# Early modulation of a diffusion block: nine weight tiles on TensorE and seven on VectorE, instead of twelve and four

### Which function is being tuned?

```python
def rms_norm(x, g):
    xf = x.astype(jnp.float32)
    y = xf * lax.rsqrt(jnp.mean(xf * xf, axis=-1, keepdims=True) + EPS)
    return (y * g.astype(jnp.float32)).astype(x.dtype)

def adaln(cond, w, b):
    m = jax.nn.silu(cond) @ w + b
    return jnp.split(m, 3, axis=-1)              # shift, scale, gate

def modulate(h, shift, scale):
    return h * (1 + scale) + shift

# layer 0 of the first block
shift, scale, gate = adaln(c, ada_w[0], ada_b[0])
h = modulate(rms_norm(x, norm_g[0]), shift[:, None], scale[:, None])
shift_c, scale_c, gate_c = adaln(c_ctx, ada_w[0], ada_b[0])
hc = modulate(rms_norm(ctx, norm_g[0]), shift_c, scale_c)
p = h @ w_in                                     # na_ssd_w_in, and so on
pc = hc @ w_in[:, base:]
...
```

### What does the change do?

VectorE takes seven tiles, in three places (w[3] and parts of yT and hT that are free by then), TensorE nine; one of them is the last quarter of block 2, whose other three are VectorE's, and the last tile comes in w[3]. The first tile of TensorE is loaded ahead of the tokens, in two halves, and c and c_ctx are loaded first as one small tile; the other small parameters come after the tokens. ScalarE alone copies the turned tokens and takes the squares' sums from the token rows with an accumulating activation; VectorE spreads them over a diagonal for TensorE. The scales are added up before TensorE's last tile, the shifts after it. The first query tile is loaded in two halves, and the save of the x columns moves behind the third weight load.

```diff
--- before.py
+++ after.py
...
     prm = L(4, P)
     sil, sil_e = L(32), L(32)
     xrow = L(4, D)
-    arow = L(2, 4 * TILE)
-    eacc = L(2, 4 * TILE)
+    eaccs = {2: L(2, 4 * TILE), 3: L(2, 4 * TILE)}
+    crow, squares_of_rows, one_zero = L(P), L(4), L(4)
     L = Lay(work, WORK)
     qraw, qhat = L(2, T), L(2, T)
@@ -288,9 +289,15 @@
-    EARLY = 4
+    EARLY_PE = [(2, 3)] + [(b, q) for b in range(2) for q in range(4)]
+    EARLY_DVE = [(3, q) for q in range(4)] + [(2, q) for q in range(3)]
+    EARLY_SLOT = [0, 1, 2, 0, 1, 2, 1, 2, 3]
+    EARLY_PLACE = [0, 1, 2, 0, 1, 2, 1]
...
+    def early_columns(b, q, chunks=range(4)):
+        return w_ada[0][:, 4 * q + chunks[0]:4 * q + chunks[-1] + 1, b * 4 * TILE:(b + 1) * 4 * TILE]
+    arow = [hT[0:2, EIGHT + 4 * n:EIGHT + 4 * n + 4, T:2 * T] for n in range(2)]
+    early_places = [w3.rearrange("p (a b) -> p a b", a=4),
+                    yT[:, 0:DC, :].rearrange("p a b -> p (a b)").rearrange("p (a b) -> p a b", a=4),
+                    hT[:, :, 0:T]]
     XC = lambda a, k: hT[:, EIGHT * k:EIGHT * (k + 1), a * T:(a + 1) * T]
...
+    xt_pe, xt_act = sem("xt_pe"), sem("xt_act")
...
@@ -438,10 +454,17 @@
                 wait(gp, late_taken, 8 * i + c - 1)
                 gp.dma_start(aring[:, c % 2, :, :], src).then_inc(late_in[c % 2], 16)
-        for t in range(4):
-            wait(gp, early_taken, t)
-            gp.dma_start(w3.rearrange("p (a b) -> p a b", a=4), w_ada[0][:, 4 * t:4 * t + 4, 12 * TILE:16 * TILE]).then_inc(
-                early_in, 16)
+        for t, (b, q) in enumerate(EARLY_DVE):
+            place = EARLY_PLACE[t]
+            earlier = [m for m in range(t) if EARLY_PLACE[m] == place]
+            if earlier:
+                gp.wait_ge(early_taken, earlier[-1] + 1)
+            if place < 2:
+                gp.dma_start(early_places[place], early_columns(b, q)).then_inc(early_v[place], 16)
+            else:
+                for kc in range(4):
+                    gp.dma_start(hT[:, 4 * kc:4 * kc + 4, 0:T], early_columns(b, q, (kc,)).rearrange(
+                        "p a (b c) -> p (a b) c", c=T)).then_inc(early_v[place], 16)
         gp.wait_ge(x_saved, 16)
         gp.wait_ge(norm_mul, DC)
         iterations(gp, 8, late_chunks)
@@ -449,7 +472,9 @@
     @block.sync
     def _(sp):
-        sp.dma_start(cst[:, :], ins["consts"]).then_inc(consts_in, 16)
+        sp.dma_start(IDENT, ins["consts"][:, 0:P]).then_inc(c_in, 16)
+        for k, src in enumerate((ins["c"][0], ins["c_ctx"])):
+            sp.dma_start(crow[16 * k:16 * k + 16, :], src.rearrange("(a b) -> a b", b=P)).then_inc(c_in, 16)
         def early(q):
             return w[q][:, :, :].rearrange("p a b -> p (a b)").rearrange("p (a b) -> p a b", a=4)
@@ -462,13 +487,20 @@
             return start + i * TILE if isinstance(i, int) else sp.snap(i * TILE + start)
-        for u in range(12):
-            wait(sp, ada_used, u - 2)
-            sp.dma_start(early(u % 3), w_ada[0][:, 4 * (u % 4):4 * (u % 4) + 4, (u // 4) * 4 * TILE:(u // 4 + 1) * 4 * TILE]
-                         ).then_inc(w_loaded[u % 3], 16)
-        sp.wait_ge(xt_dve, DC // 2)
-        sp.wait_ge(xt_act, DC // 2)
-        sp.dma_start(x_scratch, xT[:, :, :].rearrange("p a b -> p (a b)")).then_inc(x_saved, 16)
+        for t, (b, q) in enumerate(EARLY_PE[:8]):
+            earlier = [m for m in range(t) if EARLY_SLOT[m] == EARLY_SLOT[t]]
+            if earlier:
+                sp.wait_ge(ada_used, earlier[-1] + 1)
+            if t == 0:
+                sp.dma_start(early(0)[:, 0:2, :], early_columns(b, q, (0, 1))).then_inc(early_half, 16)
+                sp.dma_start(early(0)[:, 2:4, :], early_columns(b, q, (2, 3))).then_inc(w_loaded[0], 16)
+            else:
+                sp.dma_start(early(EARLY_SLOT[t]), early_columns(b, q)).then_inc(w_loaded[EARLY_SLOT[t]], 16)
+        sp.wait_ge(early_taken, 4)
+        b, q = EARLY_PE[8]
+        sp.dma_start(early(3)[:, 0:2, :], early_columns(b, q, (0, 1))).then_inc(early_half, 16)
+        sp.dma_start(early(3)[:, 2:4, :], early_columns(b, q, (2, 3))).then_inc(w_loaded[3], 16)
         def slot_free(phase, i, s):
...
             if n < 3:
-                sp.wait_ge(ada_used, 10 + n)
+                sp.wait_ge(ada_used, (4, 7, 8)[n])
             else:
                 sp.wait_ge(acc_full, na_filled(n - 3))
             at = (COL_Q, COL_GATE, COL_K, COL_V)[n % 4] + (n // 4) * TILE
-            load(na_slot(n), w_in[:, :, at:at + TILE])
+            if n == 0:
+                sp.dma_start(w[0][:, 0:EIGHT, :], w_in[:, 0:EIGHT, at:at + TILE]).then_inc(q_half, 16)
+                sp.dma_start(w[0][:, EIGHT:DC, :], w_in[:, EIGHT:DC, at:at + TILE]).then_inc(w_loaded[0], 16)
+            else:
+                load(na_slot(n), w_in[:, :, at:at + TILE])
+            if n == 2:
+                sp.wait_ge(xt_act, EIGHT)
+                sp.dma_start(x_scratch, xT[:, :, :].rearrange("p a b -> p (a b)")).then_inc(x_saved, 16)
             if n % 4 == 1 and n > 4:
                 na_biases(n // 4 - 1)
         na_biases(7)
@@ -610,16 +649,21 @@
             return last
-        pe.wait_ge(consts_in, 16)
-        pe.wait_ge(c_in, 64)
-        tr(bank[2][:, 0:P], prm[:, 0, :]).then_inc(cols_pe, 1)
-        def x_turned(kc):
-            wait(pe, xt_dve if kc % 2 == 0 else xt_act, kc // 2)
-            for tb in range(4):
-                last = tr(bank[1 if kc % 2 == 0 else 5][:, tb * P:(tb + 1) * P], xrow[:, tb, kc * P:(kc + 1) * P])
-            last.then_inc(xt_pe, 1)
+        pe.wait_ge(c_in, 48)
+        tr(bank[2][:, 0:32], crow[0:32, :], 32).then_inc(cols_pe, 1)
+        def rows_turned(k):
+            pe.wait_ge((x_in, ctx_in)[k], 32)
+            for m in range(EIGHT):
+                n = EIGHT * k + m
+                wait(pe, xt_act, n - 1)
+                for c in range(2):
+                    for tb in range(2):
+                        last = tr(bank[(1, 5)[n % 2]][:, (2 * c + tb) * P:(2 * c + tb + 1) * P],
+                                  xrow[:, 2 * k + tb, (2 * m + c) * P:(2 * m + c + 1) * P])
+                last.then_inc(xt_pe, 1)
         def norm_sums(n, width):
             pe.wait_ge(norm_sum, n + 1)
@@ -633,47 +677,73 @@
         pe.wait_ge(c_silu, 1)
         pair = sil.rearrange("p (a b) -> p b a", a=2)
-        def early_turn(b):
-            pe.wait_ge(ada_row, 2 * b + 2)
-            for ch in range(8):
-                last = mm(bank[0][:, b * 16 + ch * 2:b * 16 + ch * 2 + 2], arow[0:2, b % 2, ch * P:(ch + 1) * P],
-                          IDENT[0:2, 0:2])
-            last.then_inc(ada_turned, 1)
-        for u in range(12):
-            b, q, s = u // 4, u % 4, u % 3
-            rows_of = (bank[3][:, :], bank[4][:, :]) if b % 2 == 0 else (wide[:, 0:512], wide[:, 512:1024])
-            if q == 0:
-                wait(pe, ada_row, 2 * (b - 1))
-            pe.wait_ge(w_loaded[s], 16 * (u // 3 + 1))
+        def early_place(b, ch):
+            at = (b % 2) * 16 + ch * 2
+            return bank[0 if b < 2 else 3][:, at:at + 2]
+        def early_tile(t):
+            b, q = EARLY_PE[t]
+            s = EARLY_SLOT[t]
+            if t in (0, 8):
+                pe.wait_ge(early_half, 16 if t == 0 else 32)
+            else:
+                pe.wait_ge(w_loaded[s], 16 * (1 + EARLY_SLOT[:t].count(s)))
             tile = w[s][:, :, :].rearrange("p a b -> p (a b)").rearrange("p (a b) -> p a b", a=4)
             for kc in range(4):
+                if t in (0, 8) and kc == 2:
+                    pe.wait_ge(w_loaded[s], 16)
                 for half in range(2):
-                    last = mm(rows_of[half][0:2, :], pair[:, 4 * q + kc, :],
-                              tile[:, kc, half * 512:(half + 1) * 512], q + kc == 0, q + kc == 6)
+                    last = mm(wide[0:2, half * 512:(half + 1) * 512], pair[:, 4 * q + kc, :],
+                              tile[:, kc, half * 512:(half + 1) * 512], t in (0, 1, 5) and kc == 0, t in (0, 4, 8) and kc == 3)
             last.then_inc(ada_used, 1)
-            if u == 5:
-                pe.wait_ge(x_in, 64)
-                for kc in range(DC):
-                    x_turned(kc)
-            if u == 6:
-                early_turn(0)
-                pe.wait_ge(params_in, 16 * 17)
-                for n in range(1, 4):
-                    last = tr(bank[2][:, n * P:(n + 1) * P], prm[:, n, :])
-                last.then_inc(cols_pe, 1)
-            if u == 10:
-                early_turn(1)
+        def early_turn(n, b):
+            pe.wait_ge(ada_row, 2 * n + 2)
+            for ch in range(8):
+                row = arow[n % 2][:, ch // 2, (ch % 2) * P:(ch % 2 + 1) * P]
+                last = mm(early_place(b, ch), row, IDENT[0:2, 0:2], n < 2 and ch == 0, n == 2 and ch == 7, True)
+            return last
+        def early_sums(b):
+            for ch in range(8):
+                for k in range(2):
```

(197 more changed lines are left out.)

### Where does the old version spend its time?

One profiled execution on the slowest core, in us unless ns is written; L12 is line 12 of the kernel. 1 busy time (PEld: TensorE's weight loads), 2 busy tenths in 40 slices (PEclk: granted clock), 3 DMA queues, 4 the chain that ended last, 5 costly groups with the idle time before them and its releaser, 6 DMA issues. The chain is left out here.

```text
span 2711.8 us, 45920 instructions
## 1 busy us (share of the span) xinstructions
PE 2670.9 (98%) x19376; PEld 2409.5 (89%) x19376; DVE 1667.5 (61%) x2875; ACT 467.1 (17%) x918; POOL 51.3 (2%) x72
## 2 busy tenths in 40 slices
PE   6999999999999999999999999999999999999999
PEld 1399999999997877777778999999999999999999
DVE  3686767776675566666655536556566655555643
ACT  0231211121111222222220002111111111121211
POOL 0000000000000000000000000000000000000000
PEclk9999999999999999999999999999999999999999
DMA  9855755575545333333354455555554554455542
GB/s 387 306 166 198 228 179 182 187 243 169 187 152 183 115 113 113 112 112 112 112 201 154 149 164 171 171 163 177 156 180 159 155 156 146 144 150 158 162 136 82
DMA packets 381819, 453.86 MB, mean 167 GB/s; under 512 B 20596, under 2 KB 351848, under 8 KB 380648
## 3 DMA queue, kind: packets, MB, share of 16 engines
q1 hardware_dynamic: 351520, 356.69, 42.8%
q0 software_dynamic: 19520, 75.50, 7.7%
q10 hardware_dynamic: 10632, 19.51, 1.9%
HBM read 443.49 MB, written 8.19 MB: 167 GB/s over the span
## 5 line engine op out<-in xcount | busy, mean ns | idle before, releaser
L583 PE MATMUL bank<-hT,w 128*128 128x128 f32 (+2 forms) x6240 | 898.1, 302 | 6.1 <-ACT hT L1295 4.6
L583 PEld LDWEIGHTS bank<-hT,w 128*128 128x128 f32 x6240 | 786.7, 193 | 100.0 <-issue 85.4
L583 PE MATMUL bank<-yT,w 128*128 128x128 f32 (+1 forms) x3776 | 526.3, 299 | 1.0 <-DVE yT L2228 1.0
L583 PEld LDWEIGHTS bank<-yT,w 128*128 128x128 f32 x3776 | 493.2, 192 | 22.8 <-DVE yT L2228 1.2
L1295 ACT ACTIVATE work<-bank 128x512 f32<-128x512 f32 (+3 forms) x294 | 151.5, 522 | 1264.1 <-PE bank L583 1212.1
L583 PE MATMUL bank<-hT,work 128*128 128x128 f32 x2672 | 316.8, 275 | 0.0
L583 PEld LDWEIGHTS bank<-hT,work 128*128 128x128 f32 x2672 | 307.5, 192 | 0.0
L583 PEld LDWEIGHTS bank<-w,hT 128*128 128x128 f32 x1792 | 245.0, 191 | 19.3 <-issue 5.7
L583 PE MATMUL bank<-w,hT 128*128 128x128 f32 (+2 forms) x1792 | 261.4, 305 | 0.0
L1295 ACT ACTIVATE work<-work 128x512 f32<-128x512 f32 (+3 forms) x299 | 168.3, 569 | 276.1 <-DVE work L2078 156.3
L1923 DVE SCALAR_TENSOR_TENSOR work<-xT,silc,work 128x512 f32<-128x512 f32 x240 | 180.3, 751 | 33.5 <-DMA xT<-in_ada_w 26.7
(11 more groups left out here) (219 smaller groups left out, 2432.4 us busy)
## 6 DMA issues: line engine op xcount, KB each, us to landing
w<-in_na_ssd_w_in SPq DMA_DIRECT2D x48, 2048.0 KB, 11.4
xT<-in_ada_w POOLq DMA_DIRECT2D x64, 1024.0 KB, 8.6
w<-in_sc_w_in SPq DMA_DIRECT2D x32, 2048.0 KB, 10.2
w<-in_w_in SPq DMA_DIRECT2D x32, 2048.0 KB, 9.9
w<-in_na_ssd_w_out SPq DMA_DIRECT2D x16, 2048.0 KB, 9.5
w<-in_ada_w SPq DMA_DIRECT2D x12, 2048.0 KB, 12.0
w<-in_na_ssd_w_in SPq DMA_DIRECT2D x16, 1024.0 KB, 8.7
w<-in_sc_w_out SPq DMA_DIRECT2D x8, 2048.0 KB, 8.3
```

Of the source, the lines that this page charges most:

```text
L583: return nc.tensor.matmul(dst, lhsT, rhs, start=start, stop=stop, skip_group_check=free)
```

### How fast was the old version?

| | before |
|---|---|
| runs, median (lowest to highest) | 2716.08 us (2714.85 to 2718.82) |
| the profiled execution's own time | 2714.01 us |
| its span | 2711.8 us |
| TensorE matmul busy | 2670.9 us, 98% |
| VectorE busy | 1667.5 us, 61% |
| ScalarE busy | 467.1 us, 17% |
| DMA | 453.86 MB, mean 167 GB/s |
| mean granted clock of TensorE | 0.995 of full speed |

### What was predicted before the run?

TensorE's chain bounds the start: tokens near 27 us, tiles 55, turned tokens 12, small matmuls 14, waits 6 make 114 us; with the last rows, first projection near 118 us instead of 133.39. Predicted 2700 us, range 2692 to 2712 us.

### Did it help?

New time over old: 0.998, so close to no change.

| | before | after |
|---|---|---|
| median (lowest to highest), 20 runs each | 2715.86 us (2713.58 to 2718.82) | 2710.69 us (2707.49 to 2714.18) |
| ratio, 95% interval | | 0.998 (0.9973 to 0.9986) |
| span of the profiled execution | 2711.8 us | 2709.0 us |
| first projection begins | 133.39 us | 129.57 us |
| from there to the end of the span | 2578.4 us | 2579.4 us |

The kernel became 5.2 us faster by the medians, a third of the 15 to 16 us that were forecast. From the first projection to the end it takes the same in the profiled execution of every kernel of this study (2578.1 to 2579.8 us), so the start of that projection tells where a gain or loss comes from; it came 3.8 us sooner.

What follows compares the result with a forecast made beforehand.

Steps and rivals of the forecast that it cites:

- Direction and place: Whole kernel: TensorE sets the end, the first projection starts 15 to 16 us sooner, and nothing behind it grows.
- VectorE: Before the first projection: VectorE's seven tiles take 70 us, start near 15 us and end near 95 us, ahead of TensorE.
- A tile at 6.9 us: TensorE's modulation: each tile costs 6.9 us, so three fewer save 20.8 us and eight behind the first take 55 us.
- Small matmuls at 14 us: TensorE's chain behind the tokens: small sums and turns, about as many as before plus 16 calls, take 14 us in all.
- copying and adding the last rows: Between TensorE's last tile and the first shift: copying, turning and adding takes 2 to 3 us more than the old 2.4 us.
- The tokens at 27 us: Start of TensorE's chain: the tokens come after the first tile, near 27 us.
- 6 us of waits for data: TensorE's chain behind the tokens: some 6 us of standing for data before the first projection.
- A start near 105 us as far as transfers go: Loads before the first projection: about 39 MB, an estimated 95 us at 410 GB/s, so DMA allows a start near 105 us.
- The other side: Before the first projection: badly shared queues, tokens ten microseconds late, weights colliding with the save; start unmoved, 2723 us; slower 0.05.

### Why the gain was a third of the forecast

The forecast was 15 to 16 us, from a first projection near 118 us instead of 133.39 us; it began at 129.57 us, and the range of times held the 2710.69 us only at its upper edge. The main cause of the small gain is TensorE's clock: from its fifth modulation tile to the first projection TensorE lost 7.3 us in stretches at half clock, set off by a wait and by runs of small matmuls. The second cause, worth some 4 us, lies ahead of that: up to the fifth tile the transfers set the pace. By the forecast's own terms the fifth tile begins near 68 us and the first projection 50 us behind it; measured are 72.39 us and 57.2 us. The account of TensorE up to the first projection, summed from both timelines:

| TensorE | before | after | difference |
|---|---|---|---|
| modulation tiles, 12 and 9 | 87.3 us | 73.3 us | -14.0 us |
| ... the same at 7.03 us each | 84.4 us | 63.3 us | -21.1 us |
| ... the first tile above 7.03 us | 2.1 us | 2.5 us | +0.4 us |
| ... the others above 7.03 us each (half clock) | 0.9 us | 7.6 us | +6.7 us |
| small matmuls, norm sum, parameters | 11.9 us | 16.5 us | +4.6 us |
| tokens turned | 11.7 us | 12.0 us | +0.3 us |
| waits | 23.6 us | 28.6 us | +5.0 us |
| first projection begins (rows overlap a little) | 133.4 us | 129.6 us | -3.8 us |

- **Direction and place: right.** TensorE's chain to the first projection sets the start, and nothing behind it grew by much: from the first projection to the end it is 2578.4 us before and 2579.4 us after.
- **VectorE: right in what counts.** Seven tiles were to end near 95 us, ahead of TensorE; they ended at 100.0 us, and VectorE then waited 16.3 us for TensorE.
- **A tile at 6.9 us: the step that failed most.** The forecast took eight tiles behind the tokens at 55 us, a price read where three tiles stood back to back at full clock. They took 63.8 us. The granted clock was 0.50 in part of the second tile (behind the transposes and the turned rows), of the fifth (behind a wait for its data), and behind the 6.1 us and 3.6 us runs of small matmuls that the change puts between tiles. From the fifth tile on that is 1.66 + 2.72 + 1.69 us in tiles and 0.44 + 0.75 us in turned rows, together 7.3 us. With the small calls spread between the tiles' own calls all tiles behind the fifth kept 2.4 GHz, and the first projection began 5.25 us sooner, at 124.32 us (1.66 us of it is the fifth tile, which the edit does not touch; from the fifth tile's end on, the order is worth 3.3 us, since mixing costs time of its own). With half of the sums left out it began 7.4 us sooner, twice the 3.6 us of the calls that were missing. The kernel before had such a fall too, near 130 us and 5 us into a run of 5.9 us of small matmuls, but no tile stood behind it (busy time of PE, PEld, DVE, ACT, POOL; then clock, DMA share, GB/s):

```profile
130.00:131.00 1.00, 0.96 (x6) 0.87 (x5) 0.01 (x1) 0.00 (x0) 0.00 (x0) 0.54 1.10 347
```

  The Trainium skill, page "TensorE: Matmul & The Clock Gate", section "What's actually happening", says that the throttled state is the default and activity releases it, with 1.2 and 2.4 GHz as the two levels; the trace agrees with the two levels (0.50 and 1.00), and shows in addition that an engine that is 100% busy with small matmuls can lose its clock.
- **Small matmuls at 14 us: in sum about right.** Those behind the tokens took 16.2 us, 1.2 us of it by half clock. But the forecast had 4.4 to 5.4 us more for copying and adding the last rows, and the waits there were only 2.1 us; both terms together were 18.2 us, against 18.4 to 19.4 us. The change set against the 21 us that it saves on tiles 4.6 us of such calls, 3.7 us of them the sums over partitions for a second block.
- **The tokens at 27 us: wrong, but of little account.** They came at 33.0 us. Issued ahead of the first tile they were turned from 29.3 us on, and the first projection moved by 0.6 us only.
- **6 us of waits for data: the transfers were reckoned as a sum and not by queue.** TensorE waited only 3.4 us for weights behind the tokens, but because the tokens were 6 us late: with tokens at 27 us and all else at the forecast's prices (12 us of turning, three tiles at 6.9 us, 2.6 us of small calls) it would have stood 10 us before the fifth tile, an estimate from these terms. It began that tile at 72.39 us, when its weights landed, and within half a microsecond of that in four edited kernels in which VectorE's loads were issued as in the change, whatever TensorE did before. From 50 to 72 us the queue of TensorE's tiles and that of VectorE's were served alike:

```profile
DMA packets 2666, 8.67 MB, mean 394 GB/s; under 512 B 296, under 2 KB 589, under 8 KB 2664
## 3 DMA queue, kind: packets, MB, share of 16 engines
q1 hardware_dynamic: 1085, 4.31, 50.0%
q0 software_dynamic: 1080, 4.19, 49.5%
```

  In the kernel before, the same stretch gave TensorE's tiles 6.78 MB and VectorE's 1.74 MB. So VectorE's three more tiles don't only take work from TensorE, they take half of the transfers while TensorE waits. With VectorE's third tile held back until the tokens were there, the fifth tile came at 67.4 us. The Trainium skill, page "DMA: Bandwidth & Descriptors", section "Queues, rings and completion order", says that each DMA engine goes round between the queues it has work for, and the 50.0% and 49.5% agree.
- **A start near 105 us as far as transfers go: not reached for another reason.** From 92 to 96 us nothing was moved, because the eighth tile's load waits for the sixth to be used. That cost TensorE 0.84 us; behind the fifth tile it is the chain of TensorE that counts.
- **The other side.** The forecast's worst case was that late tokens and a save of columns that collides with the weights leave the start where it was. Neither decided anything. A kernel did get slower, to 2717.32 us, in another way: with the small calls spread and VectorE's third tile held back, VectorE ended a little later, TensorE waited 6.2 us for its sums, and then worked for 21 us at half clock.

What stays open: why the clock fell behind the wait for the fifth tile in the changed kernel and not in the one with the small calls spread, with the same instructions up to there. Such a fall is worth 1.7 us. It is part of a spread that the executions of the change show as well: their mean granted clock goes from 0.989 (2714.18 us) to 0.994 (2707.49 us), where the kernel before has 0.993 to 0.996. Open is also the first tile: it took 9.50 us where the rows show a clock of 1.00 (9.09 us before the change). The three largest items (clock, small matmuls, waits) overlap in cause, and no run undid one of them whole and left the others.

### What carries over to other kernels?

Before work is moved off TensorE, count what it leaves behind there: small matmuls and new waits cost their own time and here then cost 1.7 to 2.7 us more in the next big matmuls, by the clock. Try small calls between large ones rather than in a run of their own (here worth 3.3 us), and see first that no late operand stands in that order. When two engines each have a queue of weights, the one on the critical path gets only its share; look at whose data lands last, and not at the longest wait, which may hide behind it.

### What did the runs show of the hardware?

- The granted clock fell while TensorE was 100% busy: after the change at 86 us, in 6.1 us of matmuls with two moving columns (81.00 to 86.98 us), and in the kernel before near 130 us, in 5.9 us of such matmuls.
- A tile with two small calls behind each of its own ran at full clock where it began at full clock (1.49 us for two records of the tile and four small ones) and at 0.50 for 21 us where it began after a wait of 6.2 us (2.74 us for the same). So one late operand cost 6.2 us of waiting and 10 us of clock in the eight groups behind it (8 x (2.74 - 1.49) us).
- After the change, behind 10.8 us of idle time, the clock was 0.50 and rose near 38 us, with only transposes issued since 33.0 us; from 42 to 44 us it was 0.50 once more, in the tile behind the transposes and 1.94 us of turned rows.
